# Attention with exponentials over three key tiles, value sums in two banks shared with the fill work, and the convolution's modulation in single pieces

**Trace summary.** How to read it: one execution, slowest core, us unless ns; L and a number is a source line. 1 busy time by engine, 2 the same in 40 slices (tenths; PEclk the granted TensorE clock), 3 DMA queues, 4 the chain that set the end, 5 groups by cost and what they waited for, 6 DMA issues and landing times.

```text
span 1189.0 us, 17479 instructions; the slowest of 8 cores (1180.3 to 1189.0 us)
## 1 busy us (share of the span) xinstructions
PE 1111.4 (93%) x5308; PEld 480.4 (40%) x5308; DVE 582.2 (49%) x723; ACT 537.9 (45%) x709; POOL 177.2 (15%) x331
## 2 busy tenths in 40 slices
PE   1498899899999999999989999999999999999996
PEld 0243344333443333444434444444444434444442
DVE  5617864698856555535454343111744543433113
ACT  1546475899999999322641111113222621111112
POOL 1115410000110000321111111111111111111101
PEclk9999999999999999999999999999999989999998
DMA  9984130001433221997435455455993445545523
GB/s 170 179 210 89 27 61 9 10 18 18 66 49 66 36 36 27 149 190 131 72 56 86 72 75 76 67 76 94 203 214 66 72 71 80 79 72 73 72 35 141
DMA packets 69317, 100.98 MB, mean 85 GB/s; under 512 B 20976, under 2 KB 28656, under 8 KB 69232
## 3 DMA queue, kind: packets, MB, share of 16 engines
q0 software_dynamic: 41024, 68.99, 37.9%
q1 hardware_dynamic: 27776, 30.10, 9.6%
q10 hardware_dynamic: 432, 0.79, 0.2%
HBM read 153.21 MB, written 8.39 MB: 136 GB/s over the span
## 4 chain that ended last, share of the span: by engine, by line
PE 86%; ACT 5%; issue 2%; DVE 2%; DMA 2%; SPq 1%; POOLq 0%; ACTq 0%; POOL 0%; DVEq 0%
PE psb L1043 24%; PE psb L817 20%; PE psb L1056 13%; PE psb L945 9%; PE psb L963 8%; PE psb L880 5%; PE psb L924 3%; DMA U<-x_t 2%; ACT U L1152 2%; PE psb L974 1%; ACT xha L1152 1%; PE psb L850 1%; PE psb L991 1%; DVE hT L1287 1%; PE psb L822 1%
## 5 line engine op out<-in xcount | busy, mean ns | idle before, releaser
L1152 ACT ACTIVATE U<-psb 128x1024 bf16<-128x1024 f32 x171 | 169.6, 1021 | 10.2 <-PE psb L945 9.3
L945 PE MATMUL psb<-U,KV 128*128 128x512 bf16 x512 | 151.6, 377 | 8.0 <-ACT xha L1152 4.0
L1088 ACT ACTIVATE tt<-psb 128x512 f32<-128x512 f32 x93 | 55.3, 597 | 212.6 <-PE psb L1043 119.5
L1403 DVE RECIPROCAL tt<-psb 64x512 f32<-64x512 f32 x32 | 107.4, 3355 | 76.9 <-PE psb L963 76.5
L1043 PE MATMUL psb<-U,KV 128*128 128x512 bf16 x640 | 141.8, 383 | 0.0
L1425 DVE SCALAR_TENSOR_TENSOR U<-psb,small,U 128x512 f32<-128x512 f32 x64 | 48.0, 750 | 152.3 <-PE psb L1056 125.8
L963 PE MATMUL psb<-U,KV 128*128 128x512 bf16 x342 | 101.5, 378 | 0.4 <-ACT U L1152 0.4
L1043 PE MATMUL psb<-U,wr 128*128 128x512 bf16 x432 | 96.4, 384 | 2.9 <-DVE tt L1445 2.9
L1043 PEld LDWEIGHTS psb<-U,KV 128*128 128x128 bf16 x640 | 63.4, 99 | 77.9 <-issue 4.2
L1152 ACT ACTIVATE xha<-psb 128x1024 bf16<-128x1024 f32 x85 | 86.7, 1020 | 4.0 <-PE psb L945 3.8
L1088 ACT ACTIVATE wq<-psb 128x512 f32<-128x512 f32 x50 | 29.8, 597 | 116.3 <-PE psb L1043 77.3
(11 more groups left out here) (191 smaller groups left out, 1467.4 us busy)
## 6 DMA issues: line engine op xcount, KB each, us to landing
KV<-w_gu_c POOLq DMA_DIRECT2D x44, 256.0 KB, 4.6
U<-x_t SPq DMA_DIRECT2D x32, 256.0 KB, 5.8
wr<-w_ada_c POOLq DMA_DIRECT2D x32, 256.0 KB, 5.8
U<-x_t SPq DMA_DIRECT2D x16, 512.0 KB, 17.1
out<-U SPq DMA_DIRECT2D x29, 256.0 KB, 3.7
wr<-w_gu_c POOLq DMA_DIRECT2D x28, 256.0 KB, 4.7
KV<-w_ada_c POOLq DMA_DIRECT2D x4, 1024.0 KB, 30.7
KV<-w_gate_c POOLq DMA_DIRECT2D x16, 256.0 KB, 6.8
```

The source lines that it names most:

```text
L945: m = e.matmul(bank(2 * (N % 2) + i), kT[:, hd, kt * 128:(kt + 1) * 128], qT[:, hd, :], start=True, stop=True)
L1088: e.activation(out=tiles[i], in_=bank(T.bank[label][0]), func=AF.Tanh, scale=0.5).then_inc(s[sem], 1)
L1152: e.activation(out=pT[N % NPT], in_=PSB[N % 2][:, :], func=AF.Exp, scale=ATTN_SCALE).then_inc(s["exp"], 1)
L1403: e.reciprocal(out=rec[o, :], in_=b[dn, lo:lo + 512]).then_inc(s["rc"], 1)
```

**Old kernel.**

- time, median of 3 runs: 1191.01 us (1189.46 to 1259.74)
- the profiled execution's own time: 1190.58 us
- its span, slowest core (0): 1189.0 us, clock 0.989
- the other cores' spans: 1180.3 to 1185.2 us
- PE busy in the span: 1111.4 us (93%)
- DVE, ACT busy: 582.2 us (49%), 537.9 us (45%)
- first S matmul, first gate matmul (L817) of the last stage: 208.34 us, 475.77 us
- in 200 to 476 us: PE, ACT, DVE busy: 266.87, 256.51, 183.18 us
- in 240 to 280 us: DVE busy: 18.44 and 19.14 of 20 us
- DVE product after the reciprocal (L1405), mean: 689 ns
- zn's two passes over 1024 columns (L1373, L1375), mean: 1217 and 1225 ns
- zn's pass over 512 columns (L1378), mean: 548 ns
- ACT tanh of 1024 columns (L1164), mean: 1052 ns
- one group of four mod columns on PE (L822), 32 matmuls: 0.78 us

**Reference program.**

```python
h = rms_norm(x, g_norm_mix) * (1.0 + scale_m) + shift_m
q_a, kv_a, k_rope, conv_in, gate_logits = split(h @ w_in)
q_nope, q_rope = heads(rms_norm(q_a, g_q_a) @ w_q_up)       # 8 heads, 64 + 32, rope on the 32
k_nope, v = heads(rms_norm(kv_a, g_kv_a) @ w_kv_up)         # one rotary key for all heads
p = softmax((q_nope . k_nope + q_rope . k_rope) * ATTN_SCALE)    # 2048 x 2048 a head
y_a = (p @ v) @ w_attn_o
z = u * sigmoid(u_gate)
z = depthwise_conv(z, w_dw, b_dw)                            # width 31, 512 channels
z = silu(layer_norm(z, g_conv_ln, b_conv_ln))
y_b = z @ w_conv_out
x = x + gate_m * ((sigmoid(g_a) * y_a + sigmoid(g_b) * y_b) @ w_out)
h2 = rms_norm(x, g_norm_ffn) * (1.0 + scale_f) + shift_f
x = x + gate_f * ((silu(h2 @ w_ffn_gate) * (h2 @ w_ffn_up)) @ w_ffn_down)
return rms_norm(x, g_final)
```

**Change tried.** The exponential is taken over three key tiles (1536 columns), across the borders of heads and groups: 171 steps in place of 256, the last one with two tiles. S takes banks 0 to 2 and 3 to 5 in turn. The values' sums of unit H go to bank 6 + H % 2, and the query heads and mod columns that are filled in go to the other one of these two banks, after the sums of H - 1 in it have been read and before those of H + 1 begin. A zn group is split in three parts that stand half a unit apart in the order, zt stands half a unit behind the last of them, and zy behind the first part of the next zn. The mods groups stand at every second unit from 15 to 29. The third buffer for the exponentials lies in `sqa`. The last stage takes the banks from 0 on in place of from 6 on. The statistics of the convolution and a few front matmuls exchange banks 4 and 5 with 6 and 7.

```diff
@@ -40,10 +40,17 @@
 NSQ = 4
 NXH = 3
 NPT = 3
+NKT = 16 * NH * NG
+NTR = (NKT + 2) // 3
 FILL = (6, 7)
 SIDE = (1, 3, 5)
-LAST = (6, 7, 0, 1, 2, 3, 4, 5)
+LAST = (0, 1, 2, 3, 4, 5, 6, 7)
 LATE = ("ga", "gb", "wao", "wco", "wo", "g", "u", "d", "st1", "st2")
+
+
+def tiles_of(n):
+
+    return range(3 * n, min(3 * n + 3, NKT))
 
 
 class Table:
@@ -69,7 +76,7 @@
 
     def use(self, label, b):
 
-        full = 0 if label[0] == "mods" else self.up("fl%d" % b)[1]
+        full = 0 if label[0] in ("mods", "pvh") else self.up("fl%d" % b)[1]
         self.bank[label] = (b, self.up("fr%d" % b)[1], full)
         self.latest[b] = label
 
@@ -111,7 +118,7 @@
         elif n < NW:
             freed = [x for i, x in enumerate(self.rings["w"]) if i % NW == n][-1]
         else:
-            freed = ("pv", 64 * NG)
+            freed = ("pv", NKT)
         self.slot[label] = (n % NP, self.up("wm%d" % (n % NP), 16), freed)
         self.loads.append(label)
         ends.append(None)
...
...
@@ -388,7 +395,7 @@
     def late_tile(label):
         n = t.ring("p", label, NTP)
         if n < NTP:
-            freed = ("zsl", 4) if n < 2 else ("ao", NH * NG) if n == 2 else t.free(("qh", NG - 1, NH - 1))
+            freed = ("zsl", 4) if n < 2 else t.free(("pvh", NH * NG - 1)) if n == 2 else t.free(("qh", NG - 1, NH - 1))
             t.tile[("p", label)] = (n, freed)
         return n
 
@@ -470,24 +477,34 @@
     t.before = {b: t.latest[b] for b in range(6)}
     t.order.append(("S", 0, 0))
     t.order.append(("S", 0, 1))
-    fills["n"] = 0
     at = {}
+
+    def put(head, kt, label):
+        at.setdefault((16 * head + kt) // 3, []).append((head, label))
+
+    parts = [("zn", j, i) for j in range(8) for i in range(3)]
+    for j in range(4):
+        parts.insert(parts.index(("zn", j + 1, 0)) + 1, ("zy", j))
+    for i, part in enumerate(parts):
+        put(1 + i // 2, 4 if i % 2 == 0 else 13, part)
+        if part[0] == "zn" and part[1] < 4 and part[2] == 2:
+            put(1 + (i + 1) // 2, 14 if i % 2 == 0 else 5, ("zt", part[1]))
     for hd in range(2, NH):
-        at.setdefault(8 * hd - 12, []).append(("qh", 0, hd))
+        put(hd - 2, 11, ("qh", 0, hd))
     for g in range(1, NG):
         for hd in range(NH):
-            at.setdefault(64 * g - 64 + 8 * hd + 10, []).append(("qh", g, hd))
-    for i, n in enumerate((84, 100, 116, 132, 148, 168, 200, 232)):
-        at.setdefault(n, []).append(("mods", i + 1))
-    for j in range(8):
-        for kind, n in (("zn", 3), ("zt", 8), ("zy", 10))[0:3 if j < 4 else 1]:
-            at.setdefault(n + 13 * j, []).append((kind, j))
-    for n in range(64 * NG):
-        if n + 2 < 64 * NG:
-            t.order.append(("S", (n + 2) // 64, (n + 2) % 64))
-        for label in at.get(n, []):
-            atom(label, FILL)
-        t.order.append(("PV", n // 64, n % 64))
+            put(8 * g + hd - 2, 11, ("qh", g, hd))
+    for i in range(8):
+        put(15 + 2 * i, 14, ("mods", i + 1))
+    for n in range(NTR):
+        if n + 2 < NTR:
+            t.order.append(("S", 0, n + 2))
+        for head, label in at.get(n, []):
+            atom(label, (7 - head % 2,))
+        for j in tiles_of(n):
+            if j % 16 == 0:
+                t.use(("pvh", j // 16), 6 + j // 16 % 2)
+        t.order.append(("PV", 0, n))
     fills["n"] = 0
     last_stage(0)
     last_stage(1)
@@ -588,7 +605,6 @@
     zsg = U3[:, 0:8192].rearrange("p (c g f n) -> p c g f n", c=4, g=4, f=4)
     xha = sb("xha", [128, NXH * GT], BF16)
     xh = [xha[:, i * GT:(i + 1) * GT] for i in range(NXH)]
-    pT = [U3[:, 8192:9216], U3[:, 9216:10240], xha[:, 0:1024]]
     cs = sb("cs", [128, S], BF16)
     wqt = sb("wq", [128, 2048], BF16)
     wq = wqt[:, :].rearrange("p (k h m) -> p k h m", k=2, h=NH)
@@ -603,6 +619,7 @@
     rec = tt[2]
     tp = list(tt) + [wqt.bitcast(F32)[:, i * GT:(i + 1) * GT] for i in range(2)] + [qat.bitcast(F32)[:, :]]
     sqa = sb("sqa", [128, NSQ * GT], BF16)
+    pT = [U3[:, 8192:9728], xha[:, 0:1536], sqa[:, 0:1536]]
     sq = [sqa[:, i * GT:(i + 1) * GT] for i in range(NSQ)]
     rs0 = sb("rs", [128, GT], F32)
     rs = [rs0[:, :], sqa.bitcast(F32)[:, 0:GT]]
@@ -622,10 +639,10 @@
     qans[1] = wrs[3][:, :].rearrange("p (k n) -> p k n", k=2)
     rsx = [rs0[:, :], reck, rs0[:, :], wrs[3].bitcast(F32)[:, :]]
 
-    PSB = [nc.alloc_psum_tensor("psb%d" % i, [128, 1024], F32) for i in range(4)]
+    PSB = nc.alloc_psum_tensor("psb", [128, 4096], F32)
 
     def bank(b, r0=0, r1=128, n=512):
-        return PSB[b // 2][r0:r1, (b % 2) * 512:(b % 2) * 512 + n]
+        return PSB[r0:r1, b * 512:b * 512 + n]
 
     def hcol(g):
 
@@ -642,7 +659,7 @@
                 "sq", "sts", "rs", "rsk", "xh", "hw", "kvn", "rpk", "krope", "krd", "kna", "zsa00", "zsa01", "zsa10", "zsa11",
                 "zsb00", "zsb01", "zsb10", "zsb11",
                 "dg", "cst", "cvr", "zsub", "zmul", "zm", "zt", "zsl", "zsd", "m2", "hv",
-                "S", "exp", "pv", "rc", "ao", "tg", "mt", "wdm", "fx", "fy", "xg", "rsp", "oe"])
+                "S", "exp", "pv", "rc", "tg", "mt", "wdm", "fx", "fy", "xg", "rsp", "oe"])
 
     with contextlib.ExitStack() as stack:
         s = {n: stack.enter_context(nc.semaphore("s_" + n)) for n in names}
@@ -798,9 +815,7 @@
                 b, n, _ = T.bank[label]
                 if label[0] in LATE and b < 6:
 
-                    e.wait_ge(s["exp"], 64 * NG)
-                    if b > 3:
-                        e.wait_ge(s["ao"], 8 * NG - 5 + b)
+                    e.wait_ge(s["exp"], NTR)
                 if n > 1:
                     e.wait_ge(s["fr%d" % b], n - 1)
                 return b, s["fl%d" % b]
@@ -831,12 +846,12 @@
                     begin(("cm",))
                     begin(("cq",))
                 e.wait_ge(s["xh"], 32 + k + 1)
-                m = e.matmul(bank(4), blk[:, :], xh[(32 + k) % NXH], start=(k == 0), stop=(k == 15))
+                m = e.matmul(bank(6), blk[:, :], xh[(32 + k) % NXH], start=(k == 0), stop=(k == 15))
                 if k == 15:
-                    m.then_inc(s["fl4"], 1)
+                    m.then_inc(s["fl6"], 1)
                 need(T.at[("sq", ("cv", k))])
-                e.matmul(bank(5), blk[:, :], sqt(("cv", k)), start=(k == 0),
-                         stop=(k == 15)).then_inc(s["fl5"] if k == 15 else s["cst"], 1)
+                e.matmul(bank(7), blk[:, :], sqt(("cv", k)), start=(k == 0),
+                         stop=(k == 15)).then_inc(s["fl7"] if k == 15 else s["cst"], 1)
 
             def q_head(label):
 
@@ -928,40 +943,34 @@
                 elif kind == "qh":
                     q_head(label)
 
-            def S_pair(g, n):
-                N = 64 * g + n
-                hd, kp = n // 8, n % 8
-                if kp == 0:
-                    need(T.free(("qh", g, hd)))
-                if N == 0:
+            def S_tiles(n):
+                for j in tiles_of(n):
+                    if j % 16 == 0:
+                        need(T.free(("qh", j // 128, j // 16 % NH)))
+                if n == 0:
                     e.wait_ge(s["krd"], 32 * NG)
-                if N < 2:
-                    for b in (2 * N, 2 * N + 1):
+                if n < 2:
+                    for b in range(3 * n, 3 * n + 3):
                         need(T.free(T.before[b]))
                 else:
-                    e.wait_ge(s["exp"], N - 1)
-                for i in range(2):
-                    kt = 2 * kp + i
-                    m = e.matmul(bank(2 * (N % 2) + i), kT[:, hd, kt * 128:(kt + 1) * 128], qT[:, hd, :], start=True, stop=True)
+                    e.wait_ge(s["exp"], n - 1)
+                for j in tiles_of(n):
+                    hd, kt = j // 16 % NH, j % 16
+                    m = e.matmul(bank(3 * (n % 2) + j - 3 * n), kT[:, hd, kt * 128:(kt + 1) * 128], qT[:, hd, :], start=True, stop=True)
                 m.then_inc(s["S"], 1)
 
             def v_and_ones(kt, hd):
                 at = VA + (kt * 4 + hd // 2) * 192 + 64 * (hd % 2)
                 return KV[:, at:at + 128]
 
-            def PV_pair(g, n):
-                N = 64 * g + n
-                hd, kp = n // 8, n % 8
-                if kp == 0:
-                    if 8 * g + hd >= 2:
-                        e.wait_ge(s["ao"], 8 * g + hd - 1)
-                    else:
-                        need(T.free(T.before[4 + hd]))
-                e.wait_ge(s["exp"], N + 1)
-                for i in range(2):
-                    kt = 2 * kp + i
-                    m = e.matmul(bank(4 + hd % 2), v_and_ones(kt, hd), pT[N % NPT][:, i * 512:(i + 1) * 512], start=(kt == 0), stop=(kt == 15))
-                m.then_inc(s["pv"], 1)
+            def PV_tiles(n):
+                e.wait_ge(s["exp"], n + 1)
+                for j in tiles_of(n):
+                    H, kt, i = j // 16, j % 16, j - 3 * n
+                    if kt == 0:
+                        begin(("pvh", H))
```

(70 more changed lines are left out.)

**Estimate beforehand.** ScalarE binds heads 0 to 14 (118 us), TensorE heads 15 to 30 (124); last head and ramps 9, VectorE hand-overs perhaps 2: stage 253 us, 14 to 15 less. Kernel 1177 us, 8 in 10 between 1169 and 1189.

**Outcome.** Change in run time: -1.1%.

| | before | after |
|---|---|---|
| runs without a disturbed die | 1189.46 to 1191.01 us | 1175.61, 1178.18 us |
| ratio to before | | 0.9886, 95% interval 0.9856 to 0.9917 |
| profiled span, slowest core | 1189.0 us (core 0) | 1174.0 us (core 1) |
| other cores' spans | 1180.3 to 1185.2 us | 1169.1 to 1172.5 us |
| stage: first score matmul to first gate matmul | 267.4 us on every core | 254.7 us on core 1, 256.3 us on the other seven |

Of the five runs of the kernel after three had cores at a lower clock than the rest, so their median (1204.63 us) is no measure of it; the ratio leaves such runs out. The kernel became 1.1% faster, 13 to 14 us. Of these, 11.1 us on seven cores and 12.7 us on one lie in the attention stage.

What follows compares the result with a forecast made beforehand.

Steps and rivals of the forecast that it cites:

- The pace of the long exponential: End of the attention stage, ScalarE: 0.956 us per 1024 columns plus 0.424 us for 512 more, so one every 1.38 us.
- The longer step: Attention stage, ScalarE: 171 exponentials over three tiles take 236 us where 256 need 245 us, 9 us less.
- The early gap: Attention stage before 240 us: 6 us of gaps, through VectorE's reciprocal and whole modulation group; finer pieces remove them.
- the danger that the prediction named: Attention stage: VectorE's hand-over of shared value banks stalling TensorE by 1 us in each of 30 heads would give 1206 us.
- TensorE's floor: Attention stage: TensorE's matmuls need 240 us in all; it binds in heads 15 to 30, 124 us.
- what follows the stage keeps its length: Everything after the attention stage: bound by TensorE, length unchanged.
- The new bank order of the last stage: Last stage: worth nothing, since TensorE has no wait there.

**Why the total was right and two of its terms were not.**

**The main cause.** The kernel is 1.1% faster (ratio 0.9886) because exponentials over three key tiles use six score banks and so hide the round trip of a score buffer between ScalarE and TensorE. With everything else of the change in place and exponentials over two tiles in two buffers the kernel took 1.0005 of the time before; with two tiles in three buffers, in the same six banks as the three-tile steps, it took 0.9880. The number of ScalarE instructions is not the cause (256 in the one, 171 in the other, and both are as fast); the wait for a free score buffer is. Per key tile ScalarE went from 0.478 us (0.956 / 2) to 0.444 us (1.333 / 3); two tiles in three buffers reach 0.452 us (0.903 / 2), so fewer instructions are worth at most the small rest.

The round trip is seen in the kernel before, at 461 to 464 us (core 0; TensorE's timeline, then ScalarE's: start us, us, what):

```profile
462.71 0.59 PE L945 MATMUL psb<-U,KV 128*128 128x512 bf16 x2
...
464.62 0.59 PE L945 MATMUL psb<-U,KV 128*128 128x512 bf16 x2
```

```profile
461.55 1.02 ACT L1152 ACTIVATE xha<-psb 128x1024 bf16<-128x1024 f32 x1
462.54 1.94 ACT L1152 ACTIVATE U<-psb 128x1024 bf16<-128x1024 f32 x2
464.45 1.02 ACT L1152 ACTIVATE xha<-psb 128x1024 bf16<-128x1024 f32 x1
```

The exponential that starts at 461.55 ends at 462.57. Its buffer's next score matmuls start at 462.71, 0.14 later, and end at 463.30. The exponential of these starts at about 463.46 (the second of the pair, which together last 1.94 us). That is 1.91 us for two steps, or 0.956 us for one, while ScalarE alone starts one every 0.90 us, as two tiles in three buffers show (448.60, 449.50, 450.40 and 451.31 us). The ScalarE rows give no sign of it: each instruction overlaps the next, the engine reads as 97% busy from 420 to 460 us, and no wait is listed from 461 to 474 us.

**The pace of the long exponential: the step that was mis-sized.** The prediction took the 0.956 us between two exponentials for ScalarE's own pace and added 0.424 us for 512 columns more, 1.38 us. The addition was right and the base was not: 0.90 plus 0.42 is 1.33 us, which is what was measured (starts at 257.39, 258.74, 260.07 and 261.40 us). With two buffers of three tiles and the same 0.14 and 0.16 us the round trip is 1.45 + 0.14 + 0.81 + 0.16 = 2.56 us for two steps, less than twice 1.33, and no longer binds. The longer step came out at 12.4 us (267.1 less 254.7 us of the stage, two tiles against three, all else alike) where 9 were forecast. The Trainium skill, "ScalarE: Activation LUTs", section "What ACT_TABLE_LOAD costs", gives 186 ns plus 0.833 ns a column for such an instruction and says that neighbours overlap by about 93 ns; by that, an estimate, 1024 columns would come every 0.95 us and 1536 every 1.37. The durations agree (1.02 and 1.46 us measured), but the overlap measured here is larger, 0.12 to 0.13 us (1.021 less 0.903 and 1.459 less 1.333), and the measured paces decide.

**The early gap: the step that failed.** The prediction said that finer modulation pieces (each LayerNorm group of the convolution cut in three on VectorE) also remove the gap before 240 us, worth about 5 us. With two-tile exponentials and the old score and value banks, so that of the change little but the pieces and the new places of the fill work was left, the ratio was 0.9995 and the stage 0.6 us shorter: worth nothing. The gap only changes its place. From the first 10 us of the stage on to its 95th, these are TensorE's idle times in the kernel before (core 3), and then in the one with the pieces and the old banks (core 2):

```profile
221.31 0.59 PE L945 MATMUL psb<-U,KV 128*128 128x512 bf16 x2 [1.82 <-ACT xha L1152]
236.73 0.59 PE L945 MATMUL psb<-U,KV 128*128 128x512 bf16 x2 [1.86 <-ACT U L1152]
250.61 0.59 PE L945 MATMUL psb<-U,KV 128*128 128x512 bf16 x2 [0.16 <-ACT U L1152]
264.48 0.59 PE L945 MATMUL psb<-U,KV 128*128 128x512 bf16 x2 [0.83 <-ACT xha L1152]
270.79 0.59 PE L945 MATMUL psb<-U,KV 128*128 128x512 bf16 x2 [0.17 <-ACT xha L1152]
```

```profile
237.46 0.59 PE L959 MATMUL psb<-U,KV 128*128 128x512 bf16 x2 [2.26 <-ACT sqa L1163]
254.21 0.59 PE L959 MATMUL psb<-U,KV 128*128 128x512 bf16 x2 [0.83 <-ACT U L1163]
270.96 0.59 PE L959 MATMUL psb<-U,KV 128*128 128x512 bf16 x2 [0.83 <-ACT xha L1163]
287.93 0.38 PE L959 MATMUL psb<-U,KV 128*128 128x512 bf16 x1 [1.05 <-ACT sqa L1163]
```

These sum to 4.8 and 5.0 us; over the whole stage TensorE waits 7.7 and 7.8 us. A tanh takes 1.05 us of ScalarE wherever it stands, the first of them with a table load of 1.28 us, and the score buffers run dry behind it. The part of the gap that was VectorE's, which the prediction took for all of it, was 0.92 us, the wait of the second tanh for the whole LayerNorm group (the kernel before, core 3):

```profile
234.62 1.06 ACT L1164 ACTIVATE tt<-U 128x1024 f32<-128x1024 f32 x1 [0.92 <-DVE U L1378]
```

The same page and section of the Trainium skill give about 1283 ns for the load, which the trace shows too, and 2.66 us with a drain. In the kernel after (core 1) the load and all that hangs on it stood 1.31 us between the exponential before it (to 233.30 us) and the tanh (from 234.61 us), and the measured time decides.

What the pieces do is to make the shared banks affordable. With exponentials over three tiles and whole LayerNorm groups the stage took 263.9 to 264.2 us against 256.3 us on cores with the same clock dip, and TensorE waited 10.0 us for VectorE where it waits 0.7 us after. So the danger that the prediction named, VectorE's hand-over of a bank that serves the values' sums and the next query head in turn, was real, and the pieces keep it off. What is left of it is at most 2.8 us (stage 254.7 to 251.9 us with a reciprocal of 64 columns in place of 512); the prediction had 2. Only 0.7 us of that stands in the trace as TensorE's waits for VectorE, and what makes the rest stays open.

**TensorE's floor: right.** The prediction let TensorE bind from head 15 on, at 124 us for heads 15 to 30. The part of the stage from the first `mod` columns on, heads 16 to 31, took 126.5 us, and with a third of ScalarE's columns left out still 125.4 us. That is why the change gives 12 us and not the 17 us by which the exponentials' own time fell (256 x 0.956 less 171 x 1.333). The stage's sum, 253 us forecast, came out at 254.7 us, and at 256.3 us with a clock dip that was not forecast.

**The rest.** That what follows the stage keeps its length was right: core 3 took 709.9 us there before and 709.0 us after. The new bank order of the last stage was forecast to be worth nothing because TensorE has no wait there. It does have some, 6.1 us for VectorE and 1.7 us for ScalarE behind the stage before, and 5.8 and 1.7 us after, so the change leaves them as they are. The order was not tried alone in the kernel after. The forecast of 1177 us was met (1175.6 and 1178.2 us in the runs) partly by luck, because the errors nearly cancel: the exponentials gave 3 us more than forecast, the early gap 5 us less, and the clock dip took 1.6 us. The cores of one execution also differ, by up to 3 us ahead of the stage (203.8 to 207.1 us after) and by up to 5 us behind it (708.6 to 713.8 us).

**What to carry to other kernels.**

A steady distance between two instructions of a busy engine is not yet its pace: follow one buffer round its loop (consumer, wait, producer, wait, consumer), divide by the number of buffers, and compare. If the two agree, the loop may be what binds, and then a third buffer is worth as much as a longer instruction, here 1.2% with the same six banks. When two uses share a buffer through a slow engine, cut the other work of that engine into pieces: here pieces of about 1.2 us in place of 3.5 us in one go kept 7.7 us of the stage. Alone the pieces bring nothing.

**What the runs showed of the hardware that had not been expected.**

The kernel after lets TensorE idle for 2.25 us behind the first tanh (the longest idle time in the stage before was 1.87 us on any core). On seven of the eight cores its granted clock then fell to half, 1.2 in place of 2.4 GHz, though TensorE had been near full use before. The stretches of core 3 (us, PE busy, PEld, DVE, ACT, POOL, PEclk, DMA share, GB/s):

```profile
230.00:234.00 4.00, 3.10 (x14) 1.07 (x12) 3.71 (x3) 3.84 (x4) 0.00 (x0) 1.00 0.01 2
234.00:236.00 2.00, 0.56 (x3) 0.32 (x4) 1.80 (x2) 2.00 (x2) 0.00 (x0) 1.00 0.00 0
236.00:239.00 3.00, 3.00 (x10) 1.07 (x8) 0.00 (x0) 2.10 (x3) 0.00 (x0) 0.53 0.16 34
239.00:240.00 1.00, 1.00 (x5) 0.41 (x4) 0.32 (x1) 1.00 (x1) 0.00 (x0) 0.69 0.30 64
240.00:244.00 4.00, 4.00 (x20) 1.66 (x18) 2.86 (x3) 3.22 (x4) 0.00 (x0) 1.00 0.12 25
```

The same kernel's core 1, whose clock stayed at 1.00 behind the same idle time, has a stage of 254.7 us and the others 256.3 us: the dip costs 1.6 us. With two tiles in two buffers an idle time of 2.26 us was followed by a dip on five of eight cores, with the short reciprocal (2.25 us) and with two tiles in three buffers (2.09 us) on three of eight, and with three tiles and whole LayerNorm groups (2.38 us) on all eight. No core dipped in the stage of the kernel before (longest 1.87 us) or of the one with exponentials of 1024 of the 1536 columns (1.64 us). The length alone does not decide: with two tiles and whole groups 2.26 us were followed by a dip on five cores and 2.06 us later on all eight, and in the kernel with three tiles and whole groups an idle time of 2.25 us some 12 us earlier was followed by no dip on any core.

The Trainium skill, "TensorE: Matmul & The Clock Gate", section "What's actually happening", has the same two clock levels, and its section "Terms" puts the penalty at the time spent below full clock times one less the granted share. By that, an estimate, the dip would cost 1.7 us: granted shares of 0.53 over 3 us and 0.69 over 1 us are some 3.4 us at half clock. The measured 1.6 us agree.
